# A norm prologue with its loads in another order and its steps staggered over tiles

### What does this kernel compute?

```python
def reference(x, norm_mix_g, w_in, w_pool, pool_scale, conv_w, w_out, norm_ffn_g, ...):
    h = rmsnorm(x, norm_mix_g[l])                       # (8192, 2048)
    proj = jnp.einsum('bsd,dc->bsc', h, w_in[l])        # 4096 columns
    y_a = multiscale_pool(u_pool, w_pool[l], pool_scale[l])
    y_b = short_gated_conv(b_gate, c_gate, v, conv_w[l])
    x = x + jnp.einsum('bsc,cd->bsd', mixed, w_out[l])  # mixed = [y_a, y_b]
    h2 = rmsnorm(x, norm_ffn_g[l])
    x = x + hierarchical_moe(h2, ...)                   # 32 experts, two for each token
    return rmsnorm(x, norm_final_g)
```

### Which lines change?

The constants that go through SyncE's queue are loaded behind the token tiles, and the halo tile goes last. The loop is staggered: the statistics of three tiles come first, then in each step one tile is multiplied and transposed, the tile before it is copied out, and the statistics of the tile three further on are issued. The transposes alternate between banks 6, 7 and banks 4, 5.

```diff
-        for dst, src in ((ident_f, ident_d[:, :]), (iota_f, iota_d[:, :]), (br, b_r[:, :]),
...
-            t = k.dma("sp", dst, src, cd_sp, nodep=True)
-        r_cf.w = t
         k.dma("sp", gb, g1.partition_broadcast(P), k.dsem("gb"), W=[r_gb], nodep=True)
         gb_ds = k.dsems[-1]
+
+        def load_consts_sp():
+            for dst, src in ((ident_f, ident_d[:, :]), (iota_f, iota_d[:, :]), (br, b_r[:, :]),
...
+                t = k.dma("sp", dst, src, cd_sp, nodep=True)
+            r_cf.w = t
...
-        for ti in range(NT + 1):
+        for ti in list(range(1, NT + 1)) + [0]:
...
+        load_consts_sp()
...
+        seq = list(range(1, NT + 1)) + [0]
+        pos_of = {ti: pos for pos, ti in enumerate(seq)}
+
+        def tp_bank(ti, half):
+            return (6 if pos_of[ti] % 2 == 0 else 4) + half
+
         def norm_apply(ti):
...
-            hb = hn[ti % 2]
+            par = pos_of[ti] % 2
+            hb = hn[par]
...
             for half in range(2):
-                b = 6 + half
+                b = tp_bank(ti, half)
...
-                k.op("pe", emit_tp, R=[r_hn[ti % 2], r_cb], W=[rb[b]])
+                k.op("pe", emit_tp, R=[r_hn[par], r_cb], W=[rb[b]])
+
+        def norm_evac(ti):
+            n = npt[ti]
+            toff = 0 if ti == 0 else HALO + (ti - 1) * P
+            for half in range(2):
+                b = tp_bank(ti, half)
                 dst = hT[:, half * 8:half * 8 + 8, toff:toff + n]
...
-        for ti in range(NT + 1):
+        for ti in seq[0:3]:
             norm_stats(ti)
-            if ti >= 1:
-                norm_apply(ti - 1)
-        norm_apply(NT)
+        for pos, ti in enumerate(seq):
+            norm_apply(ti)
+            if pos >= 1:
+                norm_evac(seq[pos - 1])
+            if pos + 3 < len(seq):
+                norm_stats(seq[pos + 3])
+        norm_evac(seq[-1])
```

More of the change, by code:

```diff
@@ L229, in build_nc @@
         cd_pl = k.dsem("c_pl")
-        for dst, src in ((ident_f, ident_d[:, :]), (iota_f, iota_d[:, :]), (br, b_r[:, :]),
-                         (pscale, pscale_d[:, :]), (convw, convw_d.rearrange("p (j c) -> p j c", j=8)),
-                         (invcnt, invcnt_d.rearrange("p (g t) -> p g t", g=4)),
-                         (wr_sb, w_r.rearrange("(k p) n -> p k n", p=P))):
-            t = k.dma("sp", dst, src, cd_sp, nodep=True)
-        r_cf.w = t
         k.dma("sp", gb, g1.partition_broadcast(P), k.dsem("gb"), W=[r_gb], nodep=True)
         gb_ds = k.dsems[-1]
+        def load_consts_sp():
+            for dst, src in ((ident_f, ident_d[:, :]), (iota_f, iota_d[:, :]), (br, b_r[:, :]),
+                             (pscale, pscale_d[:, :]), (convw, convw_d.rearrange("p (j c) -> p j c", j=8)),
+                             (invcnt, invcnt_d.rearrange("p (g t) -> p g t", g=4)),
+                             (wr_sb, w_r.rearrange("(k p) n -> p k n", p=P))):
+                t = k.dma("sp", dst, src, cd_sp, nodep=True)
+            r_cf.w = t
         mixT = A.alloc(KD * TOK, BF16).rearrange("p (c t) -> p c t", c=KD)
@@ L281, in norm_stats @@
             k.op("dve", lambda h: h.reciprocal(out=rstd[:, ti:ti + 1], in_=rs[:, ti:ti + 1]), R=[r_rs], W=[r_rstd])
+        seq = list(range(1, NT + 1)) + [0]
+        pos_of = {ti: pos for pos, ti in enumerate(seq)}
+        def tp_bank(ti, half):
+            return (6 if pos_of[ti] % 2 == 0 else 4) + half
         def norm_apply(ti):
             n = npt[ti]
-            toff = 0 if ti == 0 else HALO + (ti - 1) * P
-            hb = hn[ti % 2]
+            par = pos_of[ti] % 2
+            hb = hn[par]
             k.op("dve", lambda h: h.scalar_tensor_tensor(
                 out=hb[0:n, :], in0=xsrc[ti], scalar=rstd[0:n, ti:ti + 1], in1=gb[0:n, :],
-                op0=ALU.mult, op1=ALU.mult), R=[r_x[ti], r_rstd, r_gb], W=[r_hn[ti % 2]])
+                op0=ALU.mult, op1=ALU.mult), R=[r_x[ti], r_rstd, r_gb], W=[r_hn[par]])
             for half in range(2):
-                b = 6 + half
+                b = tp_bank(ti, half)
                 def emit_tp(h, half=half, b=b):
```

### What does the profiler show before the change?

One profiled execution on the slowest core, in us unless ns is written; L12 is line 12 of the kernel. 1 busy time (PEld: TensorE's weight loads), 2 busy tenths in 40 slices (PEclk: granted clock), 3 DMA queues, 4 the chain that ended last, 5 costly groups with the idle time before them and its releaser, 6 DMA issues.

```text
span 3043.8 us, 32250 instructions; the slowest of 8 cores (3022.1 to 3043.8 us)
## 1 busy us (share of the span) xinstructions
PE 2067.8 (68%) x11434; PEld 1035.5 (34%) x11604; DVE 1109.4 (36%) x1733; ACT 288.1 (9%) x476; POOL 199.2 (7%) x244
## 2 busy tenths in 40 slices
PE   1799897656666666676666676666666666666673
PEld 1344446523333333333333333333333333333331
DVE  2442222303333333333334333333333333333336
ACT  2111102000000000000000000000000000000002
POOL 0011002100000000000000000000000000000000
PEclk9999996577777777777778777777777878777775
DMA  7487530199999999999999999999999999999993
GB/s 161 49 88 73 63 56 1 26 168 167 171 169 171 170 168 172 168 171 171 169 172 169 171 170 171 171 169 170 171 171 169 171 171 170 169 170 171 171 178 135
DMA packets 166615, 451.08 MB, mean 148 GB/s; under 512 B 72624, under 2 KB 82096, under 8 KB 147632
## 3 DMA queue, kind: packets, MB, share of 16 engines
q0 software_dynamic: 160768, 428.46, 88.3%
q1 hardware_dynamic: 5696, 20.55, 1.9%
HBM read 869.04 MB, written 8.39 MB: 288 GB/s over the span
## 4 chain that ended last, share of the span: by engine, by line
DMA 46%; PE 36%; DVE 10%; issue 6%; ACT 1%; SPq 0%; DVEq 0%; ACTq 0%; POOLq 0%; POOL 0%
DMA arena<-w_up 43%; PE pb L769 7%; PE pb L752 6%; DVE arena L692 5%; PE pb L734 5%; PE pb L461 4%; PE pb L386 4%; PE pb L385 4%; DVE arena L703 2%; PE pb L689 2%; PE pb L533 2%; DMA arena<-w_down 1%; PE pb L808 1%; PE pb L711 1%; DMA arena<-w_gate 1%
## 5 line engine op out<-in xcount | busy, mean ns | idle before, releaser
L692 DVE TENSOR_TENSOR arena<-pb,arena 128x512 f32<-128x512 f32 x1024 | 701.1, 692 | 825.8 <-PE pb L689 758.1
L752 PE MATMUL pb<-arena 128*128 128x512 bf16 x1984 | 668.8, 507 | 258.2 <-DMA arena<-w_gate 163.5
L689 PE MATMUL pb<-arena 128*128 128x512 bf16 x1023 | 405.1, 416 | 396.0 <-DVE arena L692 372.6
L752 PEld LDWEIGHTS pb<-arena 128*128 128x128 bf16 x2048 | 244.4, 124 | 664.3 <-issue 579.6
L689 PEld LDWEIGHTS pb<-arena 128*128 128x128 bf16 x1024 | 99.8, 98 | 687.7 <-issue 658.4
L734 PE MATMUL pb<-arena 128*128 128x128 bf16 x4096 | 284.6, 237 | 0.0
L734 PEld LDWEIGHTS pb<-arena 128*128 128x128 bf16 x4096 | 276.7, 108 | 14.7 <-issue 0.3
L773 DVE TENSOR_SCALAR arena<-pb,arena 128x512 bf16<-128x512 f32 x128 | 96.1, 751 | 425.2 <-PE pb L769 425.2
L769 PE MATMUL pb<-arena 128*128 128x512 bf16 x961 | 230.0, 388 | 10.9 <-DMA arena<-w_down 4.4
L386 PE MATMUL pb<-arena 128*128 128x512 bf16 x512 | 195.7, 382 | 7.1 <-DMA arena<-w_in 3.3
L385 PE MATMUL pb<-arena 128*128 128x512 bf16 x484 | 184.3, 381 | 1.5 <-DVE arena L368 1.3
(11 more groups left out here) (98 smaller groups left out, 1014.7 us busy)
## 6 DMA issues: line engine op xcount, KB each, us to landing
arena<-w_gate POOLq DMA_DIRECT2D x64, 2048.0 KB, 43.4
arena<-w_up POOLq DMA_DIRECT2D x64, 2048.0 KB, 41.1
arena<-w_down POOLq DMA_DIRECT2D x64, 2048.0 KB, 43.7
arena<-w_in POOLq DMA_DIRECT2D x32, 512.0 KB, 7.2
arena<-xh SPq DMA_DIRECT2D x8, 1024.0 KB, 26.2
arena<-w_out POOLq DMA_DIRECT2D x4, 2048.0 KB, 16.3
out<-arena SPq DMA_DIRECT2D x8, 1024.0 KB, 4.5
arena<-g SPq DMA_DIRECT2D x3, 1024.0 KB, 4.7
```

The costliest lines, as they stand in the source:

```text
L689: k.op("pe", lambda h, i=i, nb=nb, b=b: h.matmul(bk[b], lhsT=ST[eb][:, i * P:(i + 1) * P], rhs=Yb[eb][:, nb * 512:(nb + 1) * 512], start=T ...
L692: k.op("dve", lambda h, i=i, nb=nb, b=b: h.tensor_tensor(out=xres[:, i, nb * 512:(nb + 1) * 512], in0=bk[b], in1=xres[:, i, nb * 512:(nb + ...
L752: ins = h.matmul(bk[bb0 + nh], lhsT=Xe[:, kk, :], rhs=wv[:, k8, nh * 512:(nh + 1) * 512], start=(kk == 0), stop=(kk == KD - 1))
```

### How long did it take before?

| what | before |
|---|---|
| timed runs, median (lowest to highest) | 3078.99 us (3043.44 to 3114.54) |
| the profiled execution, its own time | 3044.88 us |
| its span on the slowest core | 3043.8 us |
| spans of all cores | 3022.1 to 3043.8 us |
| busy: PE, DVE, ACT, POOL | 68%, 36%, 9%, 7% of the span |
| moved by this core's DMA queues | 451.08 MB, mean 148 GB/s |

### What happened to the run time?

Run time went down by 0.84%.

The changed kernel took 3017.19 us (median; 3013.95 to 3088.02), the kernel before 3045.53 us in the same session. The comparison leaves out executions in which one die ran disturbed; the rest give a ratio of 0.9916, 95% interval 0.9904 to 0.9929. Of 3043 us that is 25.6 us, 22 to 29 us, where 38 us had been forecast. The profiled execution took 3023.07 us, its span was 3022.0 us.

The account below looks back on a forecast made before the run. The prediction took the serial stretch before the first projection matmul to be bound by engines waiting for each other; moving that matmul from 99.58 to near 62 us gave 3044 - 38 = 3006 us, range 2990 to 3032 us.

Parts of the forecast that it names:

- 38 us had been forecast: Before the first projection matmul: the change moves that matmul up by about 38 us, and all of it reaches the end.
- a staggered step would cost about 3.9 us: Prologue loop: 3.5 us of work on ScalarE or VectorE plus one hand-over per tile, against about 7.9 us before.
- 39 us had been set down: Prologue, up to the first projection matmul: nine staggered steps and about 4 us of draining make 39 us.
- the first tile's data should land earlier, near 20 us, ... That puts the first matmul near 62 us.: Prologue start: data near 20 us with constants no longer ahead, 3 us of statistics, then 39 us to the first projection matmul.
- 3 us had been set down: Prologue: the first tile's statistics add 3 us after its data land.
- Data hardly binds: Prologue token loads: the last is issued by 24 us and should land between 40 and 50 us, hardly holding the loop.
- The whole shift reaches the end: After the projection: everything to the barrier follows it and the expert stage keeps its pace, so all 38 us are saved.
- the rival: Expert stage: transfers run 3 us worse for each of 32 experts, 96 us, giving 3102 us; chance of slower 0.03.

### Why was the prediction right in kind and too large in size?

**Main cause of the gain: the staggered loop.** The prediction said that the prologue was serial, about 7.9 us for a tile with 3.5 us of work on either engine, and that a staggered step would cost about 3.9 us. That was right. With the staggered loop alone and the loads in their old order, the first projection matmul started at 75.4 us (mean of the cores) instead of 99.8, and the time was 0.9957 of before (0.9911 to 1.0004, by itself not clear of no change); with the order of the loads alone it started at 100.8 us, and the time was 1.0008 of before (0.9992 to 1.0024). Both together give 70.9 us and a time of 0.9916 (0.9904 to 0.9929): 24.5 of the 28.9 us come from the loop, and the order adds only 4.4 us on top of it. The step was even a little cheaper than estimated: with the loop alone the multiplies followed each other after 3.5 us in the mean (eight steps, 42.17 to 70.44 us on one core), and from the first multiply to the projection it took 32.4 us where 39 us had been set down. With the new order and w_pool, the weights of the pooling matmul, on a semaphore of its own it took 34.9 us, some waits for token loads included.

**The step that failed: "the first tile's data should land earlier, near 20 us, ... That puts the first matmul near 62 us."** Two errors in it cancelled, by luck. The data came at 12.03 us, 8 us earlier than assumed; but VectorE's queue holds three tiles' reciprocals in front of the first multiply, so that began at 22.67 us, 10.6 us after the data, where 3 us had been set down. So the sum still had the first multiply in its place, near 23 us. What it left out is the other operand of the transposes. The identity matrix shares a semaphore with w_pool on GpSimd's queue, so TensorE waited for both; the prediction looked only at the constants of SyncE's queue, which the change moves, and not at the loads that stay where they are. With the token loads issued from 1.5 us on rather than from 10.35 us, w_pool took 36.7 us to land and not 9.6, and the transposes started at 40.1 us, when the first tile was multiplied by 25.0. On one core the trace shows the cost as that gap of 15 us; the run that gave w_pool its own semaphore shows it as 14.8 us in the mean start of the projection (56.2 against 70.9). Its time was 0.9872 of before (0.9807 to 0.9937) against 0.9916; the two intervals overlap, so the size of this cost rests on the starts of the projection. With that wait gone the order of the loads was worth 19.2 us (75.4 us with the loop alone against 56.2) and not 4.4.

**"Data hardly binds" was nearly right for the tokens and wrong for the constants.** Without the wait for w_pool, ScalarE waited four times for a token load, 0.86 to 1.46 us each. It was a smaller load, w_pool with 512 KB as counted at its destination, that bound. From 8 to 13 us GpSimd's queue moved 188 packets and SyncE's 193, but SyncE's were token rows with 1.44 MB in all and GpSimd's held 0.04 MB; in the kernel before, with short constants on SyncE's queue, GpSimd's moved 1252 packets in that time.

**The whole shift reaches the end: borne out.** The first projection matmul came 28.9 us earlier, the first expert matmul 30.1 us earlier (core means 603.7 and 573.6 us), and the end 25.6 us earlier, with an interval of 22 to 29 us that holds 28.9. The runs with the loop alone (24.5 us earlier), the order alone (0.9 us later) and w_pool on its own semaphore (43.7 us earlier) agree within their wider intervals. From the first expert matmul to the end the traces show core means of 2423 to 2436 us with no relation to the start, so the rival, expert transfers that run 3 us worse for each expert (96 us), didn't occur. That is also why the saving stays at 1%: the prologue is 100 of 3044 us.

### What carries over to other kernels?

When loads are put in a new order, list for the first operation that matters every semaphore that it waits for, and where each load under it stands in all queues, not only in the queue that was edited. A load that was harmless under a shared semaphore becomes the last one as soon as larger transfers start ahead of it; a small operand that is needed first wants a semaphore of its own. And moving data earlier into a serial loop is worth nothing by itself if the loop's first step is held by something else: with the shared semaphore the new order brought the staggered loop 4.4 us, with w_pool split off 19.2 us, and the serial loop, still sharing it, nothing. The serial loop with w_pool split off was not run, so what the order alone would be worth there is open.

### What did the runs show of the hardware?

A load's time to landing depended on what the other queue carried: w_pool, issued by GpSimd at 3.3 us in every run, landed after 9.6 and 10.1 us when SyncE's queue began with the small constants, and after 36.7 to 37.4 us when that queue began with the gain and nine token loads. The DMA engines were busy in both cases; the prologue's share was at 0.9 and more in most slices of the first 50 us.

The traces show how the two queues shared the engines. The rows give packets, MB and the time of the packets as a share of the 16 engines' time, from 8 to 13 us, first for the kernel before, then for the changed one; q0 carries GpSimd's loads and q1 SyncE's.

```profile
q0 software_dynamic: 1252, 0.49, 82.9%
q1 hardware_dynamic: 1297, 0.19, 41.3%
```

```profile
q1 hardware_dynamic: 193, 1.44, 90.6%
q0 software_dynamic: 188, 0.04, 10.6%
```

In both kernels the two queues moved nearly the same number of packets. Before, SyncE's packets were short (0.19 MB in 1297), and GpSimd's queue got 1252 through; in the changed kernel they held about 7.5 KB each (1.44 MB in 193), and GpSimd's queue got 188 through. From 20 to 30 us the changed kernel moved 379 packets of either queue. The Trainium skill, page "DMA: Bandwidth & Descriptors", section "Queues, rings and completion order", says that an engine takes turns between the queues that it has work for, a packet at a time. The trace agrees from 8 us on, with 188 against 193 and 379 against 379 packets. From 3.3 to 8 us it was 20 against 164; what held GpSimd's queue back in that stretch stays open.

The small constants behind the token loads were also slow to issue on SyncE's queue, as the changed kernel's timeline of that queue shows:

```profile
7.61 0.45 SPq L118 DMA_DIRECT2D arena<-ident  x1
8.10 1.90 SPq L118 DMA_DIRECT2D arena<-iota  x1
10.04 3.48 SPq L118 DMA_DIRECT2D arena<-b_r  x1
13.56 3.58 SPq L118 DMA_DIRECT2D arena<-pscale  x1
17.17 3.12 SPq L118 DMA_DIRECT2D arena<-convw  x1
```

Issuing pscale, 4 KB, took 3.58 us behind nine token loads; ahead of them, in the kernel before, it took 0.43 us. Here nothing waited for it.
